# Hybrid encoder layer on one core: the stick-breaking columns of the input projection moved into the turns of the delta stage

### Which function is being tuned?

```python
h    = rms_norm(x, g_pre_mix) * (1 + sc_m) + sh_m        # D = 1024
proj = h @ w_in                                          # 1024 -> 3592 columns
# columns:  0:1536    q, k, v of gated DeltaNet (4 heads of 128), through a causal conv of width 4 and silu
#        1536:2048    z, its gate          2048:2056  beta and decay, 4 heads each
#        2056:3592    q, k, v of stick-breaking attention (8 heads of 64)
oa, s_new = gated_delta_rule(qa, ka, va, g, beta, s0)    # in blocks of tokens, state carried from block to block
ob        = stick_breaking(qb, k_all, v_all, ...)        # strictly causal, over all earlier tokens
x = x + gt_m * rms_norm(concat(oa, ob) @ w_out)
x = x + gt_f * rms_norm(hier_moe(norm(x)))               # 32 experts
```

### Which lines change?

The columns of stick-breaking (2056 to 3592) leave `projection` and are computed in `delta`: in the turn of a tile, TensorE multiplies the tile's transposed h, which the projection now also stores to HBM (`hT_d`), with the weights of v, k and q, which stay in SBUF for the stage. Each of the three products of a tile is put down whole at one place of the turn: v ahead of level 1 (`FIRST`), k behind level 3 (`PIECES[3]`), q behind `b_keys` and ahead of wS (`LATE`). All three go through one PSUM bank, `PB`, which ScalarE empties (`take_b`); the keys are then transposed through the same bank (`keys_over`). The new tokens' three products come at the end of the stage (`end`).

With it, `projection` is written anew: it is unrolled, its transposes of the next slab stand between the conv groups of this one, `hT` has two buffers and x a ring of three, six PSUM banks are used, beta and decay ride in z's product (two halves of 260 columns), the square root is a power on GpSimd, and the new tokens come behind slab 1, with their 32 tokens as the loaded operand, four column groups side by side. `masks` runs before `modulation`. In `delta` the sums and exponentials of the decays of all tiles are made once in front, kV comes before aV and into another bank, and some of VectorE's steps trade places.

The core of the diff (lines that move a name or a semaphore are left out):

```diff
 # build
-        g.qk_d = nc.dram_tensor("qk_d", [g.QKT, P, g.TOK], F32, kind="Internal").ap()
+        g.q_d = nc.dram_tensor("q_d", [g.QKT // 2, P, g.TOK], F32, kind="Internal").ap()
+        g.hT_d = nc.dram_tensor("hT_d", [g.T17, P, g.KT * P], F32, kind="Internal").ap()
+        masks(nc, g)
...
-            g.w_in = g.sb("w_in", [P, g.KT, g.IN_COLS], at=until_projected)
+            g.w_a = g.sb("w_a", [P, g.KT, g.OFF_QB], at=until_projected)
 # projection
+        def coming(s, j, first):
+            t = (j - first) // 2
+            return (s + 1, t) if s + 1 < SLABS and (j - first) % 2 == 0 and 0 <= t < TT else None
...
+                def turn_rows(tile):
+                    q, n = place[tile], size(tile)
+                    pe.wait_ge(s_xn, q + 1)
+                    if q:
+                        pe.wait_ge(s_h, q)
+                        pe.wait_ge(s_h2, q)
+                    for k in range(KT):
+                        last = nc.tensor.transpose(p_x[:, k, 0:n], x[q % RING][0:n, k * P:(k + 1) * P], g.ident[0:n, 0:n])
+                    last.then_inc(s_xt, 1)
...
+                    for i in range(4):
+                        out = free(("new", i))
+                        for k in range(KT):
+                            for j in range(QUARTERS):
+                                col = (i * QUARTERS + j) * P
+                                mm = nc.tensor.matmul(out[j * NEW:(j + 1) * NEW, 0:P], hTn[:, k, :], w[:, k, col:col + P],
+                                                      start=(k == 0), stop=(k == KT - 1))
...
+                for s in range(SLABS):
+                    for j in range(CT):
+                        channels(s, j)
+                        if coming(s, j, 3):
+                            turn_rows(coming(s, j, 3))
                     for t in range(TT):
+                        gates(s, t)
+                        if s == NEW_AFTER and t == 1:
+                            turn_rows("new")
+                    if s == NEW_AFTER:
+                        new_tokens()
...
 # projection, VectorE
+                    for j in range(CT):
+                        convolve(s, j)
+                        if coming(s, j, 1):
+                            mean(coming(s, j, 1))
+                        if coming(s, j, 2):
+                            normalise(coming(s, j, 2))
+                        if coming(s, j, 5):
+                            scaled(coming(s, j, 5))
 # delta, SP
+                def load_h(turn):
+                    done(sp, pe_p, turn - 3, "q")
+                    sp.dma_start(hb[turn % 2][:], g.hT_d[turn - 1].rearrange("p (k n) -> p k n", n=P)).then_inc(s_hb[turn % 2], 16)
...
+                    if turn >= 2:
+                        store_b(turn - 2)
 # delta, ScalarE
+                    flat = PB[:].rearrange("p h d -> p (h d)")
+                    out, src = {"v": (g.values[:, tile, :], flat), "k": (k_rows[:], flat), "q": (qT[:], PB[:]),
+                                "kT": (g.keysT[:, :, tile * P:(tile + 1) * P], PB[:])}[part]
+                    nc.scalar.copy(out, src).then_inc(act_p.sem, act_p.did(part))
 # delta, TensorE
+        FIRST, PIECES, LATE = 8, {1: (0, 0), 2: (0, 0), 3: (0, 8), 4: (0, 0), 5: (0, 0), 6: (0, 0)}, (8, 0)
+        PB = g.psum("d_pb", [P, H, P], at=life)
...
+                        for piece in range(self.at, self.at + pieces):
+                            u, i = divmod(piece, KT)
+                            if piece == 0:
+                                pe.wait_ge(s_hb[turn % 2], 16 * ((turn + 1) // 2))
+                                pe.wait_ge(s_er, 1)
+                            if i == 0:
+                                if turn == 1:
+                                    pe.wait_ge(s_wb[u], 16)
+                                done(pe, act_p, *((tile - 1, "kT") if u == 0 else (tile, PARTS[u - 1])))
+                            h = hb[turn % 2]
+                            if u < 2:
+                                mm = nc.tensor.matmul(PB[:].rearrange("p h d -> p (h d)"), h[:, i, :], w_b[u][:, i, :], start=(i == 0), stop=(i == KT - 1))
+                            else:
+                                c, ks = i // 2, range((i % 2) * KT // 2, (i % 2 + 1) * KT // 2)
+                                for k in ks:
+                                    mm = nc.tensor.matmul(PB[:, c, :], w_b[u][:, k, c * P:(c + 1) * P], h[:, k, :], start=(k == 0), stop=(k == KT - 1))
...
                 def body(turn, follows):
                     later, n, tile, at = shape(turn)
+                    fill = Filler(turn)
+                    fill(FIRST)
                     for l in range(1, LEVELS - 1):
-                        level(turn, l)
+                        level(turn, l, fill, *PIECES[l])
                         if follows and l in (2, 3, 4):
-                            (a_rows, a_sums, a_decay)[l - 2](turn + 1)
-                    join(turn)
+                            (a_rows, a_values, a_decay)[l - 2](turn + 1)
+                    join(turn, fill, *PIECES[LEVELS - 1])
...
                         b_keys(turn + 1)
+                    fill(LATE[0])
                     done(pe, act_c, turn, "wT")
...
+                    if follows:
+                        b_key_products(turn + 1)
                     done(pe, dve_c, turn, "v_new")
+                    done(pe, pool_b, turn, "kd")
+                    for h in range(H):
+                        mm = nc.tensor.matmul(X[1][:, h, :], kd[0:n, h, :], vn[0:n, h, :], start=True, stop=True)
+                    mm.then_inc(pe_c.sem, pe_c.did("kV"))
+                    if follows:
+                        b_lower_rows(turn + 1)
...
+                    if follows:
+                        b_query_products(turn + 1)
+                    if later:
+                        keys_over(turn)
```

More of the change, by code:

```diff
@@ new lines, in projection @@
+    place = {tile: q for q, tile in enumerate(tiles)}
+    groups = []
+    for s in range(SLABS):
+        groups += [("conv", s, j) for j in range(CT)] + [("z", s, t, half) for t in range(TT) for half in range(2)]
+        if s == NEW_AFTER:
+            groups += [("new", i) for i in range(4)] + [("new_bg",)] + [("new_turned", i) for i in range(3)]
+    number = {group: k for k, group in enumerate(groups)}
+    s_w, s_small = g.s_w_a, g.sem("p_small")
+    s_x, s_sq, s_ms, s_r, s_xn = [g.sem(f"p_x{r}") for r in range(RING)], g.sem("p_sq"), g.sem("p_ms"), g.sem("p_r"), g.sem("p_xn")
@@ L363, in projection @@
-        p_bg = g.psum("p_pbg", [P, 512], at=life)
-        p_kt = [g.psum(f"p_pk{b}", [P, TT, P], at=life) for b in range(2)]
-        def first(turn):
-            return isinstance(turn, int) and turn == 0
-        def slab_shape(turn):
-            return (1, NEW, 1, NEW) if first(turn) else (0, P, TT, SLAB)
-        def tokens(turn, n):
-            return bass.ds(g.SEQ, n) if first(turn) else bass.ds((turn - 1) * SLAB, n)
-        def last_of(tiles, zi):
-            return 1 + 2 * (TT - tiles) * zi
@@ L383, in slabs, with size, tokens @@
-        def slabs(body, prepare, eng):
-            prepare(0)
-            body(0, lambda: prepare(1))
-            with eng.Fori(1, SLABS) as turn:
-                body(turn, lambda: prepare(turn + 1))
-            body(SLABS, lambda: None)
+        bank = [g.psum(f"p_pm{b}", [P, 512], at=life) for b in range(BANKS)]
+        def size(tile):
+            return NEW if tile == "new" else P
+        def tokens(tile):
+            return slice(g.SEQ, g.TOK) if tile == "new" else slice(tile[0] * SLAB + tile[1] * P, tile[0] * SLAB + (tile[1] + 1) * P)
@@ L838, in _ @@
+                turns(sp, load_ct, body, end)
+                sp.wait_ge(s_zeros, (1 + FILL * g.TILES) * 16)
+                for part in ("v", "k", "q"):
+                    sp.wait_ge(s_store[part], 16 * g.TILES)
+                sp.wait_ge(s_new_out, 16 * (1 + 2 * P // NEW))
             @block.scalar
@@ L971, in b_products @@
                         done(pe, dve_a, turn, "qn")
+                    else:
+                        done(pe, dve_c, turn - 1, "v_new")
                     for h in range(H):
@@ L987, in level, with keys_over @@
+                def keys_over(turn):
+                    tile = turn - 1
+                    done(pe, act_p, tile, "q")
+                    for c in range(H):
+                        tr = nc.tensor.transpose(PB[:, c, :], k_rows[:, c * P:(c + 1) * P], g.ident[:])
+                    tr.then_inc(pe_p.sem, pe_p.did("kT"))
+                def level(turn, l, fill, between, after):
                     later, n, tile, at = shape(turn)
```

821 lines of the change are left out of this document (445 added, 376 removed).

### What does the profiler show before the change?

One profiled execution on the slowest core, in us unless ns is written; L12 is line 12 of the kernel. 1 busy time (PEld: TensorE's weight loads), 2 busy tenths in 40 slices (PEclk: granted clock), 3 DMA queues, 4 the chain that ended last, 5 costly groups with the idle time before them and its releaser, 6 DMA issues. The chain is left out here.

```text
span 3962.0 us, 52087 instructions
## 1 busy us (share of the span) xinstructions
PE 3418.8 (86%) x20837; PEld 2044.4 (52%) x20838; DVE 1227.9 (31%) x2190; ACT 892.9 (23%) x1332; POOL 475.8 (12%) x465
## 2 busy tenths in 40 slices
PE   5799999999978888858999899919999999999960
PEld 1454444445447777757888745504444444444430
DVE  0122130302124555548888623320000001000026
ACT  0021111111111111117888622201110111111011
POOL 0000000000013444322211000030000000000014
PEclk8779899998977888879999999959999999999985
DMA  7411111110111222221003023336576458635348
GB/s 281 147 34 40 58 40 45 50 40 35 40 49 60 89 89 89 89 73 45 27 26 107 15 98 122 106 144 236 190 260 256 175 202 323 246 127 214 111 154 301
DMA packets 223534, 478.79 MB, mean 121 GB/s; under 512 B 20032, under 2 KB 62664, under 8 KB 222342
## 3 DMA queue, kind: packets, MB, share of 16 engines
q1 hardware_dynamic: 170106, 327.12, 23.7%
q10 hardware_dynamic: 40096, 105.45, 6.8%
q0 software_dynamic: 13168, 43.84, 3.2%
HBM read 364.55 MB, written 111.81 MB: 120 GB/s over the span
## 5 line engine op out<-in xcount | busy, mean ns | idle before, releaser
L556 PE MATMUL p_pm<-hT,w_in 128*128 128x512 f32 (+1 forms) x1600 | 627.5, 560 | 8.3 <-ACT hT L451 5.3
L556 PEld LDWEIGHTS p_pm<-hT,w_in 128*128 128x128 f32 x1600 | 314.6, 221 | 319.5 <-issue 316.0
L2206 PE MATMUL e_py<-e_wd,e_hT 128*128 128x512 f32 x800 | 355.3, 597 | 16.5 <-ACT e_hT L2229 16.5
L2193 PE MATMUL e_pg<-e_wg,e_xT 128*128 128x512 f32 x800 | 353.0, 594 | 0.9 <-DVE e_xT L2250 0.9
L2193 PE MATMUL e_pu<-e_wu,e_xT 128*128 128x512 f32 x800 | 351.5, 592 | 0.0
L1609 DVE TENSOR_TENSOR_SCAN a_sums<-a_keep,a_beta 128x1032 f32<-128x1032 f32 (+1 forms) x138 | 319.1, 2312 | 32.7 <-ACT a_beta L1557 27.0
L2193 PEld LDWEIGHTS e_pg<-e_wg,e_xT 128*128 128x128 f32 x800 | 152.6, 191 | 192.9 <-issue 192.9
L1776 PE MATMUL x_po_<-w_out,x_mT 128*128 128x512 f32 (+1 forms) x544 | 244.3, 603 | 7.7 <-ACT x_mT L1819 7.7
L2193 PEld LDWEIGHTS e_pu<-e_wu,e_xT 128*128 128x128 f32 x800 | 152.0, 190 | 191.3 <-issue 191.3
L2206 PEld LDWEIGHTS e_py<-e_wd,e_hT 128*128 128x128 f32 x800 | 147.9, 190 | 194.2 <-issue 194.2
L2264 DVE TENSOR_TENSOR e_h_<-e_sg,e_pu 128x512 f32<-128x512 f32 x50 | 34.4, 687 | 655.2 <-PE e_pu L2193 655.2
(11 more groups left out here) (326 smaller groups left out, 3904.4 us busy)
## 6 DMA issues: line engine op xcount, KB each, us to landing
e_wg<-in_w_gate SPq DMA_DIRECT2D x32, 2048.0 KB, 11.4
e_wu<-in_w_up SPq DMA_DIRECT2D x32, 2048.0 KB, 16.3
e_wd<-in_w_down SPq DMA_DIRECT2D x32, 2048.0 KB, 21.0
y_d<-e_y_ ACTq DMA_DIRECT2D x50, 512.0 KB, 8.9
w_ada<-in_w_ada SPq DMA_DIRECT2D x12, 2048.0 KB, 15.3
y_d<-d_zero SPq DMA_DIRECT2D x16, 1024.0 KB
w_in<-in_w_in ACTq DMA_DIRECT2D x8, 1796.0 KB, 8.9
conv_d<-conv_out ACTq DMA_DIRECT2D x48, 256.0 KB, 2.1
```

Source lines behind the costliest of these rows:

```text
L556: mm = nc.tensor.matmul(p_mm[j % BANKS][:, 0:n], w[:, k, col:col + P], hT[:, k, 0:n], start=(k == 0), stop=(k == KT - 1))
L2193: mm = nc.tensor.matmul(out[:], xT[:, k, :], w[:, buf, k, :], start=(k == 0), stop=(k == KT - 1))
L2206: mm = nc.tensor.matmul(p_y[c][:], hT[:, f, :], wd[:, buf, f, c * (D // 2):(c + 1) * (D // 2)], start=(f == 0), stop=(f == FT - 1))
```

### What were the times without the change?

| | us |
|---|---|
| median of three runs | 3951.24 |
| lowest and highest of them | 3949.82, 3962.46 |
| the profiled execution, its own time | 3963.74 |
| its span, first to last instruction | 3962.0 |
| mean granted clock of TensorE | 0.901 |
| TensorE busy (PE) | 3418.8 (86%) |
| VectorE (DVE), ScalarE (ACT), GpSimd (POOL) busy | 1227.9, 892.9, 475.8 |

### Faster or slower?

New time over old: 0.9606, so faster.

The changed kernel takes **3796.78 us** (median of 4 runs, 3796.04 to 3800.48) against 3950.53 (3949.09 to 3962.46) for the kernel before, measured beside it: a ratio of **0.9606**, 95% interval 0.9587 to 0.9626. That is 154 us less, where 109 were forecast. The runs of the kernel before spread over 0.3 to 0.4% in every set of this study, and its profiled execution lay at their upper end; those of the changed kernel agree within 0.2%. So the two profiled spans differ by 167.1 us, 13 more than the medians. Why the kernel before spreads stays open. What follows compares the two profiles; the 13 us are inside its differences.

A forecast was written before the change was run, and what follows sets the result against it. Projection was taken as bound by TensorE's matmuls, delta's turns by a chain of engine hand-overs. Terms -350 - 65 - 1 + 5 + 278 + 26 were summed as -109, giving a median of 3842 us, range 3765 to 3918.

The forecast's parts named there:

- The slabs: Projection's four slabs: fewer products, plus transposes of x between channel groups; 534 us against 884.1, -350.
- the nine waits: Three per slab change: TensorE's transposes wait about 5.5 us for VectorE's scaling; 9.7 each with slow transposes and lower clock.
- 2.3: Slabs: cost of matmuls running at 0.50 clock for 4.5 us behind each waiting group of transposes.
- Rival A's first half: Slabs: VectorE runs ahead, so the nine stalls vanish, another 77 us gained, 3765; chance 0.16 together with A's second half.
- The new tokens: New tokens' projection: 128 products loading 32 columns and moving 128, into four PSUM quarters; 20 us for 85.5, -65.
- the middle, 18: New tokens' 128 products: 18 us, between 7 fully side by side and 28 all in series.
- The start: Before the projection's first product: four turns of x +12, lower clock 2.3, fewer w_in bytes 15 off; together -1.
- Ahead of turn 0: Before delta's turns: the sums of all tiles made at once, before the first transposes, +5.
- The turns: Delta's sixteen steps between turns: three added products make a turn 52 us; 825 against 547.3, +278.
- the 1.3 counted: Delta's levels 1 and 2: us saved per turn by following v at the full clock.
- Rivals B and C: B: clock falls in levels 1 and 2, 3898, chance 0.20. C: turn products at lower clock, 4176, chance 0.08 wholly.
- The end: Behind the last turn: last q, new tokens' 96 products (12) and two uncovered HBM round trips (5); +26.

The follow-up runs named there:

- later_turns: Changed kernel with the slabs' four transposes of the next slab's x one channel group later (behind groups 4, 6, 8, 10): 3726.65 us.
- one-quarter run: Changed kernel with the new tokens' 128 products of a column group all written into one quarter of the PSUM rows: 3844.09 us.
- wide_w_in: Changed kernel with the 768 KB of w_in per chunk it no longer loads during modulation loaded again into an unread tile: 3815.14 us.
- eighth: Changed kernel with seven eighths of the v, k and q products left out in the turns: 3551.60 us, a turn 33.9 against 51.2.
- best: Changed kernel with slab transposes one group later, q mid last level, early stores, and key transposes ahead of key and query products: 3673.06 us.
- q_join_store: Changed kernel with q in the middle of the turn's last level and the v, k, q stores issued before SP's wait for o_z: 3740.54 us.
- v_behind_2: Changed kernel with v behind level 2 instead of ahead of level 1, and k behind level 4 instead of level 3: 3818.55 us.

### Why was the prediction right, point by point?

- **The slabs** (-350, was -360.7): the order of steps, the nine waits and their length were right. Too large was the lower clock behind each: "2.3" for 4.5 us at half speed measured 0.7 to 1.9 in the timeline of the first slab (14.57 and 15.79 less 13.90), and later_turns gives 2.4 for transposes and products together, where the prediction had 0.9 and 2.3. The earlier trace rows had a stall of another shape, four tiles long. Rival A's first half, VectorE runs ahead, did not happen, but its price (77) was nearly right: later_turns made it true, for 70.
- **The new tokens** (-65, was -77.5): "the middle, 18" of 7 and 28 was the mis-sized term; 7.2 was measured, the lower end. The one-quarter run gives the upper end, 28.1. The Trainium skill, TensorEngine Tiling (Array Packing), "Performance Considerations", has four column tiles for such an operand; the trace agrees (0.056 us per product against 0.22), and the 7 estimated from it was the better choice.
- **The start** (-1, was +2.3): the masks went from the stretch ahead of the turns to here, 8.9 (SP's first transfer is issued at 11.08 in place of 2.16), neutral as forecast. Without them the start is -6.6 in two errors that partly cancel. Fewer bytes saved 26.0 of waits, not 15: wide_w_in shows that it is bytes, but not in proportion to the share left out. And the four turns of x cost 18.6 more than the one before, not 12, since TensorE waits 8.10 in front of the second of them, as its timeline shows below. VectorE normalises all four tiles ahead of the first scaling, and the fourth has no place in the ring of three until the first is transposed: SP asks for it at 147.31, and ScalarE's squares wait 5.12 for it to land.

```profile
155.38 1.94 PE L544 MATMUL p_px<-ident,x_in 128*128 128x128 f32 x8 [8.10 <-DVE hT L645]
```

- **Ahead of turn 0** (+5, was -5.3): without the masks +3.6.
- **The turns** (+278, was +263.5): 45.4 for the first (45) and 51.0 for the others on the mean (52). TensorE's idle time in a turn fell from 5.5 to 3.9, as counted. That products lie open on the chain where the change put them is shown by eighth. That levels 1 and 2 would run faster was right, but the reason, "follow v and so run at the full clock", fell: they do it without v. The gain was larger than the 1.3 counted: the path from level 1 to a_rows fell from 6.0 to 4.0, though the earlier trace rows show one of the longer turns, and in every fourth turn before it was 5.3. **Rivals B and C** both lost on the clock, 1.00 in all three products and in the levels between. The Trainium skill, TensorE: Matmul & The Clock Gate, "A second HAM failure mode: psum-queue depth-cycling", tells of a kernel whose clock swings because TensorE idles shortly between groups of matmuls. Levels 1 to 5 with their waits of 0.16 do not show it; the last level, behind waits of 0.37 and 0.42, does in every second turn of best. With both waits covered the swing is gone, but q_join_store has the same two waits and keeps the clock. So the swing occurs here, at another place than rival B's, and short waits alone do not decide it.
- **The end** (+26, was +10.9): "12" for the new tokens' 96 products measured 6.9 (1574.77 to 1581.69 in TensorE's timeline), side by side once more; q took 7.4, with no lower clock behind it; of the two round trips one shows, 2.49. In addition TensorE's wait for stick-breaking's first load fell from 9.6 to 5.9. The load itself takes 2.6 and 2.8 from its issue in the two kernels; what shrank, from 6.9 to 3.1, is the time from TensorE's last product to the end of the block, since the last turn's normalising and storing now run beside the new tokens' products.
- **The size**: every term but the start's came out better than its middle, by 10 to 15 each. Two of them, the new tokens and in part the end, go back to one row that was missing: products in different quarters.

### What carries over to other kernels?

Products that are moved into a chain of small steps cost what they take, unless their place is one where the chain waits; then they repay wait and clock at once: the same q product cost 3.4 us less a turn in the last level. Before moving one, follow what its bank and its source wait for, down to the store that another engine's list holds back. And when a wait is taken away without gain, look at the granted clock of the next idle place before giving the edit up.

### What was not expected of the hardware?

- The clock can fall in every second pass of the same instructions. In best turns of 46.9 and 48.5 us alternate nearly strictly, with q at 7.41 and about 9, while in q_join_store, with an additional wait of 0.77 earlier in the turn, it holds in all but the first. So the turns got no shorter on the mean when that idle stretch went. Other versions have other periods: every fourth turn of the kernel before was 2 us shorter, every third of v_behind_2 1.6 longer. What sets the period stays open.
- Stalls of equal length (5.08 to 5.14) were followed by groups of 14.6 to 14.9 or of 15.7 to 16.0 us, in no order that the instructions explain. Behind the same wait the lower clock cost 0.7 to 1.0 us or 1.8 to 2.1.
- The new tokens' products, with 32 columns loaded and 128 moving, ran at 1.00 throughout the 8 us, where the kernel before, as full by the profile (85.1 of 85.5 us busy), had 0.58. Why the clock was low there stays open.
